# Eight-core transformer: turned value products for pairs of heads, weighed gates turned beside the probabilities, and ScalarE high parts

## The edit

The value product is turned: the values are the fixed operand and the copied probabilities move, so a pair of heads fills the two column halves of TensorE and gives one tile of 128 features by 256 tokens. The sums come from the exponentials' accumulation. VectorE inverts them; GpSimd multiplies the gates with them (`weigh_gates`); TensorE turns a weighed gate tile behind the probabilities of a later head, into the columns 384 to 512 of the same bank; ScalarE copies both at once. VectorE multiplies the pair's product with the turned gates (`take_tile`), ScalarE writes its high part (`high_part`), GpSimd its low part (`split_tile`). The turn of the attention's result is gone, and the output product waits for low parts piece by piece. Smaller tables move into the arena to make room; the modulation steps of the latent layers are one later.

```diff
-ADA_STEPS = dict(mla=(1, 3, 5, 7, 9, 11, 13, 15), swa=(0, 2, 4, 6, 8, 10, 12, 14), fox=(0, 2, 4, 6, 8, 10, 12, 14))
+ADA_STEPS = dict(mla=(2, 4, 6, 8, 10, 12, 14, 16), swa=(0, 2, 4, 6, 8, 10, 12, 14), fox=(0, 2, 4, 6, 8, 10, 12, 14))
...
-SWA_ORDER = (0, 4, 1, 5, 2, 6, 3, 7, 8, 12, 9, 13, 10, 14, 11, 15)
+SWA_ORDER = (0, 5, 1, 4, 2, 7, 3, 6, 8, 13, 9, 12, 10, 15, 11, 14)
+SWA_TILES = (0, 2, 1, 3, 4, 6, 5, 7)
...
+        def tile_of(n, L):
+            return SWA_TILES[n] if L["kind"] == "swa" else n
+        def tile_bank(n, L):
+            if L["kind"] == "swa":
+                bank, lo = n // 2 % 2, 2 * P * (n % 2)
+            else:
+                bank, lo = n % 2, 0
+            return banks[:, 2 * L["late"][1].pair if bank else L["ada_bank"] + 1, lo:lo + 2 * P]
...
+                def weigh_gates(n):
+                    t = tile_of(n, L)
+                    pool.wait_ge(sums_inverted, HEADS * l + (n // 2 * 4 + 4 if L["kind"] == "swa" else 2 * n + 2))
+                    by = inverse[:, t % 4].unsqueeze(3).broadcast_to([P, B, 2, HD])
+                    pool.tensor_tensor(turned[:, t].rearrange("p b (a d) -> p b a d", a=2),
+                                       gate[:, :, t * P:(t + 1) * P].rearrange("p b (a d) -> p b a d", a=2), by,
+                                       ALU.mult).then_inc(gates_weighed, 1)
+                def split_tile(n):
+                    t = tile_of(n, L)
+                    whole = turned[:, t].rearrange("p b d -> p (b d)")
+                    pool.wait_ge(tile_hi, KD * l + n + 1)
+                    pool.tensor_tensor(xT_lo[:, t], whole, xT_hi[:, t].bitcast(F32), ALU.subtract).then_inc(tile_lo, 1)
                 if L["kind"] == "swa":
-                    for taken, lo, hi in SWA_GROUPS:
-                        pool.wait_ge(out_taken, HEADS * l + taken)
-                        for b in range(B):
-                            mine, by = (x[:, b, HD * (lo // 8 * 8):HD * (lo // 8 * 8 + 8)].rearrange("p (a n) -> p a n", a=2)[
-                                :, :, HD * (lo % 8):HD * (lo % 8 + hi - lo)] for x in (o, gate))
-                            ins = pool.tensor_tensor(mine, mine, by, ALU.mult)
-                        ins.then_inc(gated_heads, 1)
+                    for n in range(0, KD, 2):
+                        weigh_gates(n)
+                        weigh_gates(n + 1)
+                        if n:
+                            split_tile(n - 1)
+                        split_tile(n)
                 else:
-                    for lo, hi in GATE_GROUPS:
-                        pool.wait_ge(out_taken, HEADS * l + hi)
-                        mine = o[:, :, lo * HD:hi * HD]
-                        pool.tensor_tensor(mine, mine, gate[:, :, lo * HD:hi * HD], ALU.mult).then_inc(gated_heads, 1)
-                pool.wait_ge(gated_heads, len(GATE_GROUPS) * (l + 1))
+                    for n in range(KD):
+                        weigh_gates(n)
+                        if n:
+                            split_tile(n - 1)
+                split_tile(KD - 1)
...
+            def project(unit, attended=None):
                 bank_free(unit)
                 two = [bank_of(unit, 0), bank_of(unit, 1)]
                 k = 0
-                for _ in range(unit.pieces):
-                    if k == KD // 2:
-                        wait_put(pe, second_half)
+                for n in range(unit.pieces):
+                    if attended is not None:
+                        tiles = (3, 4, 7, 8)[n] if attended["kind"] == "swa" else PK * (n + 1)
+                        pe.wait_ge(tile_lo, KD * attended["l"] + tiles)
...
+                behind = 2 if L["kind"] == "swa" else 1
+                def turn_gates(n, b, first=6):
+                    pe.wait_ge(gates_weighed, KD * l + n + 1)
+                    return pe.transpose(banks[:, first + b, 3 * P:4 * P], turned[:, tile_of(n, L), b], ident)
                 def turn_probs(h):
                     g = g0 + h
                     pe.wait_ge(probs_ready, g + 1)
+                    if g >= 2:
+                        pe.wait_ge(probsT_ready, g - 1)
                     for c in range(3):
                         mm = pe.transpose(banks[:, 6 + g % 2, c * P:(c + 1) * P], probs[:, g % 2, c * P:(c + 1) * P], ident)
+                    if h // 2 >= behind:
+                        mm = turn_gates(h // 2 - behind, h % 2)
                     mm.then_inc(probsT_full, 1)
-                def outputs(h):
-                    g = g0 + h
-                    pe.wait_ge(probsT_ready, g + 1)
-                    if h >= HEADS - 2:
-                        pe.wait_ge(scores_taken, g0 + HEADS)
-                    elif h >= 2:
-                        pe.wait_ge(out_taken, g - 1)
+                def pair_outputs(n):
+                    g = g0 // 2 + n
+                    pe.wait_ge(probsT_ready, 2 * g + 2)
+                    free = n // 2 * 2 - 2 if L["kind"] == "swa" else n - 1
+                    if free > 0:
+                        pe.wait_ge(tile_taken, KD * l + free)
                     else:
                         wait_put(pe, late)
-                    o = outputs_of(h, L)
-                    pt = probsT[:, g % 2]
-                    pe.matmul(o[:, 0], pt[:, 0:P], v(h, 0), start=True, stop=True, skip_group_check=True)
-                    pe.matmul(o[:, 1], pt[:, P:2 * P], v(h, 0), start=False, stop=False, skip_group_check=True)
-                    pe.matmul(o[:, 1], pt[:, 2 * P:3 * P], v(h, 1), start=False, stop=True,
-                              skip_group_check=True).then_inc(out_full, 1)
+                    for block, (lo, hi), to in ((0, (0, 2 * P), 0), (1, (2 * P, 3 * P), P)):
+                        for a in range(2):
+                            head = SWA_ORDER[2 * n + a] if L["kind"] == "swa" else 2 * n + a
+                            out = tile_bank(n // 2 * 2 + head // SWA_GROUP % 2 if L["kind"] == "swa" else n, L)
+                            half = HD * (head % 2)
+                            mm = pe.matmul(out[half:half + HD, to:], v(2 * n + a, block), probsT[:, a, lo:hi],
+                                           start=block == 0, stop=block == 1, tile_position=(0, half), skip_group_check=True)
+                    mm.then_inc(pair_full, 1)
                 for i in range(HEADS + 2):
                     if ada and i == ada[0]:
...
                         ada_step(ada.index(i))
                     if 1 <= i <= HEADS:
                         turn_probs(i - 1)
-                    if i == HEADS + 1:
-                        pe.wait_ge(out_taken, g0 + HEADS - 2)
-                        turn_gated(l, 0, gated)
-                    if i >= 2:
-                        outputs(i - 2)
+                    if i >= 3 and i % 2:
+                        pair_outputs((i - 3) // 2)
+                if behind == 2:
+                    for b in range(B):
+                        mm = turn_gates(KD - 2, b)
+                    mm.then_inc(sixth_turned, 1)
+                pe.wait_ge(scores_taken, g0 + HEADS)
+                for b in range(B):
+                    mm = turn_gates(KD - 1, b, 4)
+                mm.then_inc(last_turned, 1)
...
+                pe.wait_ge(tile_taken, KD * l + (6 if L["kind"] == "swa" else 7))
+                project(L["out"][0], L)
...
+                def high_part(n):
+                    act.wait_ge(tile_taken, g0 // 2 + n + 1)
+                    act.activation(xT_hi[:, tile_of(n, L)], turned[:, tile_of(n, L)].rearrange("p b n -> p (b n)"),
+                                   ACT.Copy).then_inc(tile_hi, 1)
                 for i in range(HEADS + 1):
                     if i < HEADS:
                         g = g0 + i
...
                             act.wait_ge(probsT_full, g - 1)
                         if g >= 4:
-                            act.wait_ge(out_taken, g - 3)
+                            act.wait_ge(sums_inverted, g - 3)
                         if kind == "swa":
                             act.activation(sink_exp[:, g % 4], neg_max[:, g % 4], ACT.Exp, bias=sink[:, SWA_ORDER[i]:SWA_ORDER[i] + 1])
                         for b, (lo, hi) in enumerate(((0, P), (P, 3 * P))):
                             ins = act.activation(probs[:, g % 2, lo:hi], s_sb[:, g % 2, lo:hi], ACT.Exp,
-                                                 bias=neg_max[:, g % 4, b:b + 1], scale=-1.0)
+                                                 bias=neg_max[:, g % 4, b:b + 1], scale=-1.0,
+                                                 accum_out=row_sum[:, g % 4, b:b + 1])
                         ins.then_inc(probs_ready, 1)
+                    if i >= 5 + 2 * behind and i % 2 and i < HEADS:
+                        high_part((i - 5) // 2 - behind)
                     if i == 0:
                         for u in after_first:
                             evacuate_only(u)
...
                         act.wait_ge(probsT_full, g + 1)
                         if g >= 2:
```

(140 more changed lines are left out.)

21 lines of the change are left out of this document (4 added, 17 removed).

## What the kernel has to compute

```python
def _dense_causal(q, k, v, scale, cum=None):      # per block of 128 queries
    s = jnp.einsum('bqhd,bkhd->bhqk', q_blk, k) * scale
    ...
    p = jax.nn.softmax(s, axis=-1)
    return jnp.einsum('bhqk,bkhd->bqhd', p, v)

def _mla_branch(x, ...):
    ...
    o = _dense_causal(q_full, k_full, v, scale).reshape(B, S, MLA_WIDTH)
    return (o * jax.nn.silu(gate)) @ w_out
# swa: a window of 128 keys and a sink in the softmax's sum; fox: a forget mask; both end in (o * silu(gate)) @ w_out
...
x = _layernorm(DEEPNORM_ALPHA * x + y, ln_g[i], ln_b[i])
```

## Where the time went without the edit

| what | value |
| --- | --- |
| median of 3 runs | 767.96 us |
| profiled execution, its time / its span | 771.56 us / 769.7 us |
| cores' spans; granted clock | 750.6 to 769.7 us; 0.913 to 0.923 |
| busy of the slowest core: PE, PEld, DVE, ACT, POOL | 639.1, 501.1, 437.7, 334.0, 140.3 us |
| chain that ended last: PE, DMA, DVE, ACT, POOL | 64%, 20%, 7%, 3%, 2% |
| L1508 ScalarE exponential, x128 | 50.4 us, mean 443 ns |
| L1522 ScalarE copy of 384 columns, x64 | 31.3 us, mean 490 ns |
| L1486 ScalarE copy of 512 columns, x48 (some smaller) | 27.4 us, mean 580 ns |
| L1538 ScalarE square of 512 columns and its sum, two instructions | 0.73 us |
| first layer's attention, two heads (L1009 at 115.26 to L1009 at 119.72) | 4.46 us |
| PE busy in 387 to 417 us (third layer's attention) | 30.00 us |

### Profiler output for the unedited kernel

How to read it: one execution, slowest core, us unless ns; L and a number is a source line. 1 busy time by engine, 2 the same in 40 slices (tenths; PEclk the granted TensorE clock), 3 DMA queues, 4 the chain that set the end, 5 groups by cost and what they waited for, 6 DMA issues and landing times.

```text
span 769.7 us, 11277 instructions; the slowest of 8 cores (750.6 to 769.7 us)
## 1 busy us (share of the span) xinstructions
PE 639.1 (83%) x4244; PEld 501.1 (65%) x4244; DVE 437.7 (57%) x1021; ACT 334.0 (43%) x595; POOL 140.3 (18%) x157
## 2 busy tenths in 40 slices
PE   4989799989999999999899989999998986233333
PEld 4988666868976778997667869989876743000000
DVE  3466655574556576542745575677577434744444
ACT  4366655345456444441555345677634241200001
POOL 0106002140011121010021040080203000633320
PEclk9999899999999999999899999999999999555555
DMA  7979389769869448869788348879496999899995
GB/s 199 198 169 243 128 199 238 166 155 273 211 168 248 144 131 234 235 171 231 178 247 255 91 132 224 235 216 287 157 329 178 315 342 336 239 332 337 332 332 192
DMA packets 51701, 173.69 MB, mean 226 GB/s; under 512 B 5904, under 2 KB 14384, under 8 KB 43712
## 3 DMA queue, kind: packets, MB, share of 16 engines
q1 hardware_dynamic: 43696, 129.57, 60.3%
q0 software_dynamic: 7952, 43.42, 18.8%
HBM read 172.79 MB, written 0.17 MB: 225 GB/s over the span
## 4 chain that ended last, share of the span: by engine, by line
PE 64%; DMA 20%; DVE 7%; ACT 3%; issue 3%; POOL 2%; SPq 1%; POOLq 0%; DVEq 0%; ACTq 0%
PE banks L895 12%; PE banks L896 12%; PE banks L897 12%; DMA arena<-experts,raw 11%; DMA raw<-stream 6%; PE banks L1009 4%; PE banks L993 3%; PE banks L1069 3%; PE banks L1039 3%; PE banks L1251 3%; PE banks L962 3%; DMA arena<-tail 3%; PE banks L1087 2%; PE banks L1086 2%; PE banks L1024 1%
## 5 line engine op out<-in xcount | busy, mean ns | idle before, releaser
L1735 DVE TENSOR_TENSOR w_lo<-raw,w_hi 128x1024 fp32r<-128x1024 f32 (+2 forms) x134 | 156.4, 1171 | 147.8 <-ACT w_hi L1428 143.1
L1428 ACT ACTIVATE w_hi<-raw 128x1024 fp32r<-128x1024 f32 (+2 forms) x142 | 141.7, 1005 | 143.1 <-PE banks L897 70.3
L895 PE MATMUL banks<-w_hi,xT_hi 128*128 128x512 f32 (+2 forms) x388 | 150.0, 386 | 9.1 <-ACT arena L1474 4.9
L896 PE MATMUL banks<-w_lo,xT_hi 128*128 128x512 f32 (+2 forms) x388 | 148.4, 382 | 0.0
L897 PE MATMUL banks<-w_hi,xT_lo 128*128 128x512 f32 (+2 forms) x388 | 148.3, 382 | 0.0
L1251 PE MATMUL banks<-arena,raw 128*32 128x256 f32 (+2 forms) x448 | 43.8, 506 | 72.5 <-DVE raw L2258 70.1
L895 PEld LDWEIGHTS banks<-w_hi,xT_hi 128*128 128x128 f32 x388 | 74.7, 192 | 22.5 <-DVE w_lo L1735 5.3
L896 PEld LDWEIGHTS banks<-w_lo,xT_hi 128*128 128x128 f32 x388 | 74.8, 193 | 11.2
L897 PEld LDWEIGHTS banks<-w_hi,xT_lo 128*128 128x128 f32 x388 | 74.4, 192 | 11.8
L1251 PEld LDWEIGHTS banks<-arena,raw 128*32 128x32 f32 x448 | 11.7, 127 | 103.6 <-DVE raw L2258 95.0
L2264 DVE CUSTOM_DVE_ANT_0 arena<-arena 128x1024 f32<-128x1024 f32 x32 | 39.2, 1226 | 44.4 <-DMA arena<-experts,raw 44.3
(11 more groups left out here) (240 smaller groups left out, 1035.6 us busy)
## 6 DMA issues: line engine op xcount, KB each, us to landing
raw<-stream SPq DMA_DIRECT2D x106, 512.0 KB, 6.1
arena<-tail SPq DMA_DIRECT2D x28, 1024.0 KB, 11.6
arena<-ada_in SPq DMA_DIRECT2D x96, 256.0 KB, 5.3
raw<-stream SPq DMA_DIRECT2D x32, 424.0 KB, 6.9
arena<-ln_in POOLq DMA_DIRECT2D x4, 1024.0 KB, 6.2
arena<-x_spill POOLq DMA_DIRECT2D x2, 1024.0 KB, 19.4
raw<-stream SPq DMA_DIRECT2D x6, 256.0 KB, 5.1
arena<-x_in SPq DMA_DIRECT2D x2, 512.0 KB, 7.9
```

The costliest lines, as they stand in the source:

```text
L895: pe.matmul(out, stationary[0], moving[0], start=first, stop=False, **k)
L896: pe.matmul(out, stationary[0], moving[1], start=False, stop=False, **k)
L1428: act.activation(part(w_hi[:, s]), part(half_raw(s)), ACT.Copy).then_inc(piece_hi, 1)
L1735: dve.tensor_tensor(part(w_lo[:, s]), part(half_raw(s)), part(w_hi[:, s].bitcast(F32)), ALU.subtract).then_inc(piece_lo, 1)
```

## A guess before measuring

The prediction took GpSimd's order, which leaves ScalarE waiting for weighed gates in the attention stages, as the bound: 768 + 26 (three stages) + 3 (windowed stage) - 7 (savings) = 790 us, range 775 to 802.

## Measured

Change in run time: +7.2%.

The changed kernel takes 824.72 us, the median of 10 runs (819.96 to 835.62); the kernel before, beside it, 771.11 us (763.78 to 793.03). The ratio is 1.072, 95% interval 1.068 to 1.077: 54 us slower. The forecast was 790 us, with 802 as its upper end.

What follows compares the result with a forecast made beforehand.

Steps and rivals of the forecast that it cites:

- a ring through GpSimd's order: Attention stages: weighing n+2 follows splitting n, which needs ScalarE's high part; ScalarE awaits those gates; 26 us, windowed stage 3.
- GpSimd's terms: GpSimd's split and weighing in the attention stages: about 0.73 us for 256 columns, 1.45 us for both.
- the price of a turn of the ring: Per pair of heads: ScalarE stands 1.8 us, works about 3.5; 5.3 us at least, nearer 5.8 with modulation products.
- Split, weigh, 0.2 for hand-overs, 0.1 for the transpose, 1.8 us: ScalarE's standing time before copying probabilities: 1.45 us split and weigh, 0.2 hand-overs, 0.1 transpose, some 1.8 us.
- ScalarE's own work: Per pair: two exponentials of 0.79 us with sums (0.2 more each), two copies of 0.55, high part 0.4; about 3.5.
- the forecast had 22: Net growth over the kernel before: 26 us in three attention stages, 3 in the windowed one, less 7 saved.
- the 7 us that had been counted as saved outside the ring: Pairs outside the waiting loop save 0.4 us each, some 6 us in all; the stages' ends gain 1 us.
- 0.65 had been put: TensorE's value products for two heads side by side: about 0.65 us per pair; gates' transposes add 0.2, saving some 0.4.
- The other side: GpSimd's work hides under ScalarE's; 0.4 us for 32 pairs and 2 per stage end stand: 748 us; faster, chance 0.11.

## Looking back

### Why the forecast had the cause and missed the size

**The main cause: a ring through GpSimd's order.** The changed kernel is slower because GpSimd weighs a tile of gates only behind a split that waits for ScalarE, while ScalarE waits for those gates; with that order alone mended 60 us go. The forecast of 790 us said that weighing gate tile n+2 stands behind splitting tile n, that the split needs ScalarE's high part n, and that ScalarE, right behind that high part, waits for a copy that needs the weighed gates n+2. The runs bear this out. With GpSimd weighing one tile ahead, and nothing else changed, the kernel took 764.5 us and not 824.7, and ScalarE's idle time ahead of the copy in the last attention stage fell from 3.47 to 0.36 us. The direction was right, and the place too: the four attention stages of one core grew by 48.1 us, with 14.1, 13.8 and 17.9 us in the three stages where the ring closes five times and 2.3 in the windowed one, where it closes twice. The trace agrees with GpSimd's terms as well: 0.72 us for the split and 0.61 for the weighing, where the forecast had 1.45 us for both.

**The step that failed: the price of a turn of the ring.** The forecast took ScalarE's standing time as 1.8 us and a pair as 5.4 us in the last stage and 5.8 in the first and third. Both are too low, for two reasons that the runs tell apart: every duration was taken at the full clock, and the value product was left out of the ring. The clock is not enough alone: with it given back in the stages the kernel took 807.9 us, still above the forecast's 802.

**Reason one: the clock.** In the changed kernel TensorE stands for 2.5 us in the first turn of the last stage's ring, and for the next 14 us it is granted the lower level, 1.2 GHz: the value product takes 1.55 us and not 0.87, the scores 1.5 and not 0.8, and a pair 7.6 us. The slower products lie in the ring and stretch it. With 16 transposes of the identity put into each of TensorE's 17 waits for gates that are weighed behind a split, the granted clock of the last stage rose from 0.72 to 1.00, a pair took 5.79 us, and the kernel 16.8 us less (807.9 against 824.7). On core 5 14.8 of 195.1 us went from the attention stages, on the mean of the eight cores 17.2 of 194.7; and on core 5 the third layer's stretch from its first output product to the next layer's first product, which had started on the lower clock, took 23.2 us instead of 24.9. The Trainium skill, in "TensorE: Matmul & The Clock Gate", Part 1 (the clock gate), says that the array's clock follows how busy TensorE has been and goes down to 1.2 GHz after idling; the trace agrees in direction, with 0.72 granted in a stage in which it had been 1.00.

**Reason two: the value product in the ring.** "Split, weigh, 0.2 for hand-overs, 0.1 for the transpose, 1.8 us" held for the part named: with the value product moved ahead of the transposes ScalarE stood for 1.79 us. As the change was written, the copy also waits until the pair's product, issued behind that transpose, has read the old probabilities, and the wait is 2.65 us at the full clock. ScalarE's own work in the last stage had been put 0.4 us too high (3.5 us for a pair; 5.79 less 2.65 leaves 3.14), which hid half of this there. In the first stage nothing hid it: a pair took 6.81 us at the full clock. With the product ahead a pair took 4.92 us in the last stage and 5.80 in the first, 0.9 and 1.0 less than at the full clock with the product in the ring, and the kernel 798.6 us, 26 less than the change as made. The move also shortens TensorE's waits and gives most of the clock back, so these 26 us and the 16.8 overlap and cannot be added up.

**What the savings came to.** At the full clock with the ring closed, TensorE's waits filled, the stages were 33.3 us longer than before on core 5 (180.3 against 147.0), where the forecast had 22. Pairs of the ring dearer than forecast are some 9 us of that difference (an estimate: five times 0.95, 0.2 and 0.4 us in the first, third and last stage, twice 0.6 in the windowed one); the rest, 2 to 3 us, is what came short of the 7 us that had been counted as saved outside the ring. A pair's eight product instructions take 0.80 us where 0.65 had been put, against 1.22 for two heads before, and the gates' transposes take 0.2, so TensorE saves 0.2 us per pair rather than 0.4.

**The other side.** It was said that with the ring hidden the time would be 748 us. With GpSimd weighing one tile ahead and the value product ahead of the transposes it was 762.8 us, and the ratio to the kernel before of 0.993 (0.983 to 1.004) does not tell it from no change. With both mended the stages are shorter than before, by 11 us on the mean of the eight cores where some 20 had been counted. In the third layer a pair takes 3.83 us against 4.04, but in the last layer 3.50 against 3.31: there TensorE had gone from product to product without a wait, and now it and ScalarE wait for each other, ScalarE 0.37 us of a pair for the transposes and TensorE 0.29 for ScalarE's copy. ScalarE also has more to do: each exponential is followed by a read of its sum, so that a head's two take 0.98 us in place of 0.79.

**A cost outside the stages.** From the last layer's first output product to the closing block's first product it is 26.1 us before and 29.2 to 29.4 in all five changed kernels, on the mean of the eight cores, with the ring closed or open and the clock down or up: some 3 us that are there without the ring and without the clock's fall in the stages. In the changed kernel ScalarE, converting the closing block's first weights, stood for their transfer (core 5, behind the last output product):

```profile
623.97 1.06 ACT L1457 ACTIVATE w_hi<-raw 128x1024 fp32r<-128x1024 f32 x1 [2.36 <-DMA raw<-stream]
```

What stays open: why this transfer comes later than before was not tried, and neither was a kernel with both orders mended and its weights asked for as early as before.

### What to carry to other kernels

When a change hands work to engines that take it strictly in order, write down for each engine what the next instruction in its queue waits for, and follow it round: if the path comes back to where it began, its length is the period, whatever the busy shares say. A producer's early work (here the weighing that others wait for) belongs ahead of its late work (the split that only the stage's end needs). And where a forecast has TensorE standing in every turn, work the sum out a second time with its products at the lower clock: here TensorE stood for 1.3 to 2.9 us per turn, and the granted clock of the four attention stages was 0.72 to 0.95.

### What the runs showed of the hardware

- Work added to a wait made the kernel faster: 272 transposes of the identity (17 places of 16) took 16.8 us off. Nothing reads what they write; the granted clock of the four attention stages, each from its first value product on, went from 0.89, 0.95, 0.81 and 0.72 to 1.00 (core 5).
- The clock fell in a stage in which TensorE never waited for over 2.5 us at a time, and the length of the wait does not tell alone. In the last stage it fell at a wait of 2.5 us, was back 14 us later behind waits of 1.3 us, was down once more for a few us behind a wait of 1.45, and fell again at the next wait of 2.5. In the first stage it fell behind waits of 2.25 and 2.13 us (109.02 and 118.70), and did not at two more of 2.25 (127.07 and 133.87). Core 5 after, last stage, the gates' transpose behind three of the waits, 0.47 or 0.48 us long at the lower clock and 0.33 at the full one:

```profile
562.87 0.47 PE L1083 MATMUL banks<-kept,arena 128*128 128x128 f32 x1 [2.48 <-POOL arena L735]
...
584.35 0.33 PE L1083 MATMUL banks<-kept,arena 128*128 128x128 f32 x1 [1.31 <-POOL arena L735]
...
590.13 0.48 PE L1083 MATMUL banks<-kept,arena 128*128 128x128 f32 x1 [2.49 <-POOL arena L735]
```

- An exponential with its sum costs ScalarE a second instruction: core 5 after, the exponential of 128 columns and the read of its accumulator. The two exponentials of a head with their reads run from 575.41 to 576.39, 0.98 us, where they took 0.79 without.

```profile
575.41 0.39 ACT L1545 ACTIVATE scratch<-scratch,neg_max 128x128 f32<-128x128 f32 x1
...
575.71 0.19 ACT L1545 ACTIVATION_READ_ACCUMULATOR scratch<-scratch,neg_max 128x1 f32 x1
```

- Two heads' value products in the two column halves ran side by side: eight instructions, four of 256 columns and four of 128, in 0.80 us (core 5 after, 584.61 to the next scores at 585.41). The scores behind them, half as many columns one after another, took 0.76 us (585.41 to 586.17), so in series the product would take about 1.5 by this estimate. That matmuls in different column tiles run at the same time is what the Trainium skill says in "TensorE: Matmul & The Clock Gate", Part 3 (packing small matmuls), and the trace agrees. Before, the six product instructions of one head took 0.61 us.
